# Chunk retention moved from its own stage into the pass that projects p and g_r

## The diff under test

The retention stage is gone. Its work for a chunk is done inside the tile of the pass that projects p and g_r, which takes the tiles in backward order (1, 0, 17, 16, ..., 2): k's transposes behind k-step 0, the scores behind step 2, the state's update behind step 3, the transposes of the chunk before behind step 5, the pooling of the chunk two before behind step 6, and the outputs behind the tile. The backward state is now the one carried; the forward states are scanned in pass 0 from the tiles of k and v while they are still in SBUF, and stored. p and g_r stay in SBUF, except 16 rows at both ends of each tile of p. Both halves of the tile's product have one PSUM buffer instead of two, and the split of the next tile uses one buffer in four pieces, each overwritten when TensorE is through with it. The decay tables are made in pass 0, stored and read back. The first-layer gates are loaded into their buffer after the pass instead of in it.

```diff
 RAMP = 2
-LAM_TILES = (3, 4, 5, 6, 7)
+LAM_TILES = (3, 4, 5)
 Q_SLOTS = 4
-KV_SLOTS = 4
-GR_SLOTS = 4
+PIECES = 4
 HB = 512
 
 
...
+ORDER = [CT - 1 - t for t in range(CT)] + [NT + CT - 1 - t for t in range(CT, NT)]
...
 MOD_SLOTS = 3
 MOD_LAST = 17
...
+        def pool_scan(e, m, j):
+
             if m == 0:
-                e.wait_ge(s_gate, 1)
+                e.wait_ge(s_set, 8)
+            ge(e, s_b_U, m - 1)
+            e.wait_ge(s_y, m + 1)
+            e.tensor_tensor(scan_k[j], by_head(y_out[:, j, 0:HB]), heads(k_dec[:, 0, :]), ALU.mult).then_inc(s_b_k, 1)
+
+        def pe_scan(e, m, j):
+
+            e.wait_ge(s_b_S, m + 1)
+            e.wait_ge(s_y2, m + 1)
             e.wait_ge(s_b_k, m + 1)
             for h in range(RH):
-                mm = e.matmul(back_U(j)[:, h, :], back_scaled(j)[:, h, :], x_in[:, j, HB + h * P:HB + (h + 1) * P],
+                mm = e.matmul(scan_U[:, h, :], scan_k[j][:, h, :], y_out[:, j, HB + h * P:HB + (h + 1) * P],
                               start=True, stop=True)
             mm.then_inc(s_b_U, 1)
 
-        def dve_back(e, m, j):
-
-            if has(m, 1, NT):
+        def dve_scan(e, m, j):
+
+            if m:
                 e.wait_ge(s_b_st[1 - j], 8 * (m + j))
             e.wait_ge(s_b_S, m + 1)
             e.wait_ge(s_b_U, m + 1)
             for h in range(RH):
-                ins = e.scalar_tensor_tensor(out=back_state(1 - j)[:, h, :], in0=back_state(j)[:, h, :],
-                                             scalar=c_dec[:, 1, h:h + 1], in1=back_U(j)[:, h, :],
+                ins = e.scalar_tensor_tensor(out=scan_state[1 - j][:, h, :], in0=scan_state[j][:, h, :],
+                                             scalar=c_dec[:, 0, h:h + 1], in1=scan_U[:, h, :],
                                              op0=ALU.mult, op1=ALU.add)
             ins.then_inc(s_b_S, 1)
...
+        def scan_steps(L):
+
+            return {1: [], 2: [0, 1]}.get(L, [L - 1] if L else [])
...
+                    if p == 0:
+                        for m in scan_steps(L):
+                            dve_scan(e, m, m % 2)
+                        dve_tables(e, L)
                     if short(p) and j == 0:
...
+                if p == 0 and k in (3, 6):
+                    steps = scan_steps(L)
+                    if k == 6 or len(steps) == 2:
+                        m = steps[-1 if k == 6 else 0]
+                        pe_scan(e, m, m % 2)
...
+        def sp_tables(e, L):
+
+            if L == 5:
+                e.dma_start(rel, A["rel"]).then_inc(s_rc, 16)
+            if L == 11:
+                e.wait_ge(s_rv, 2)
+                e.dma_start(dec_rows, A["dec_rows"]).then_inc(s_rc, 16)
+            if L == 15:
+                e.wait_ge(s_ra, 4)
+                e.dma_start(tables, gate_flat[:, 0:3 * HB]).then_inc(s_tab_st, 16)
+
+        def act_tables(e, L):
+
+            if L in (7, 8):
+                if L == 7:
+                    e.wait_ge(s_set, 17)
+                    e.wait_ge(s_rc, 16)
+                for h in (2 * (L - 7), 2 * (L - 7) + 1):
+                    for d in range(2):
+                        ins = e.activation(e_rel[:, d, h, :], rel[:, d, :], ACT.Exp, scale=log_g[:, d, h:h + 1])
...
+        def dve_tables(e, L):
+
+            if L == 9:
+                e.wait_ge(s_ra, 2)
+                e.tensor_tensor(decay_mask, e_rel[:, 0], rel[:, 2:3, :].to_broadcast([P, RH, P]), ALU.mult)
+                e.tensor_tensor(e_rel[:, 1], e_rel[:, 1], rel[:, 3:4, :].to_broadcast([P, RH, P]), ALU.mult)\
+                    .then_inc(s_rv, 1)
+                e.wait_ge(s_rv, 1)
+                e.tensor_tensor(decay_mask, decay_mask, e_rel[:, 1], ALU.add).then_inc(s_rv, 1)
...
+        def act_piece(e, L, q):
+
+            p, tile = piece_of(L)
+            if q == 0:
+                e.wait_ge(s_a_in[L % 2], 16 * (base(p, lambda r: is_load(r) and not r.get("own")) // 2 + tile // 2 + 1))
+            if L == 0:
+                e.wait_ge(s_cu, NU_C - PAIRS)
+            elif q < PIECES - 1:
+                e.wait_ge(s_mk, (PIECES - 1) * (L - 1) + q + 1)
+            else:
+                e.wait_ge(s_mm, 2 + base(MIX) + L)
+            ins = e.activation(piece(a_hi[1], q), piece(a_raw[:, L % 2], q), ACT.Copy)
+            ins.then_inc(s_mh if q < PIECES - 1 else s_hi, 1)
+
+        def dve_piece(e, L, q):
+
+            if q < PIECES - 1:
+                e.wait_ge(s_mh, (PIECES - 1) * L + q + 1)
+            else:
+                e.wait_ge(s_hi, base(MIX) + L + 1)
+            ins = e.tensor_tensor(piece(a_lo[1], q), piece(a_raw[:, L % 2], q), piece(a_hi[1], q), ALU.subtract)
+            ins.then_inc(s_ml if q < PIECES - 1 else s_split, 1)
+
+        def wait_piece(e, L, k):
+
+            q, within = divmod(k, KC // PIECES)
+            if within:
                 return
...
+        def store_edges(e, a):
+
+            e.wait_ge(s_y, base(MIX) + a + 1)
+            for side, first in enumerate((0, P - HALO)):
+                e.dma_start(p_edges[ORDER[a], side], p_own[first:first + HALO, a % 2, :]).then_inc(s_edge, 16)
+
+        def load_halo(e, a):
+
+            c = ORDER[a]
+            e.wait_ge(s_edge, 32 * min(a + 2, NT))
+            ge(e, s_f_dT, a - 1)
+            edge = EDGES.get(c, 0)
+            for side, (t, end) in enumerate(((c, 0) if edge == 1 else (c - 1, 1), (c, 1) if edge == 2 else (c + 1, 0))):
+                e.dma_start(halo_in[side * P // 2:(side + 1) * P // 2, a % 2, :],
+                            p_edges[t, end].rearrange("r (g c) -> (r g) c", g=PG)).then_inc(s_h_in[a % 2], 16)
+
...
+        def sp_mix(e):
+
+            e.wait_ge(s_cu, NU_C)
+            load_q(e, 1)
+            load_state(e, 1)
+            e.dma_start(pool_halo[:, :, :, :, :], A["pool_halo"]).then_inc(s_rc, 16)
+
+            def body(i, first, last):
+                for j in range(2):
+                    L = 2 * i + j
+                    if L:
+                        store_edges(e, L - 1)
+                        load_pg(e, L - 1)
+                    if has(L, 1, NT - 1):
+                        load_kv(e, L + 1)
+                        load_state(e, L + 1)
+                    if L >= 2:
+                        load_halo(e, L - 2)
+                    if has(L, 1, NT - 1):
+                        load_q(e, L + 1)
+                    for r, c in chunks_loaded(MIX, i, j):
+                        sp_weights(e, r, c)
+                    if L == 1:
+                        sp_gate_store(e)
+                    if L + 2 < NT:
+                        sp_load(e, MIX, L + 2, i + 1, j, False)
+                    else:
+                        sp_load(e, MIX + 1, j, 0, j, True)
+
+            pairs(MIX, body)
+            store_edges(e, NT - 1)
+            load_pg(e, NT - 1)
+            load_halo(e, NT - 2)
+            load_halo(e, NT - 1)
+
+        def act_mix(e):
+
...
+            def body(L):
+                if L:
+                    ge(e, s_f_mixr, L - 1)
+                    if L == 1:
+                        for j in range(2):
+                            e.wait_ge(s_cst[j], columns_stored(NU_C, j))
+                    e.wait_ge(s_mm, 2 + base(MIX) + L)
+                    e.activation(g_r[:, :], mix_y[:, 1, :], ACT.Silu).then_inc(s_y2, 1)
+                if L < NT:
+                    if L == 0:
+                        e.wait_ge(s_mod, MOD_COLUMNS)
+                    ge(e, s_f_sc, L)
+                    e.wait_ge(s_f_T, L + 1)
                     e.activation(kT[:, :, :], kT_ps, ACT.Copy).then_inc(s_f_qkT, 1)
...
+        def dve_pool(e, a):
+
+            ge(e, s_f_pst, 16 * a)
+            e.wait_ge(s_pg_in[a % 2], PG_FROM + 16 * (a // 2 + 1))
+            e.wait_ge(s_f_dT, a + 1)
+            e.tensor_tensor(mixT_p[:, :, :], dT_ps, pg_in[:, a % 2], ALU.mult).then_inc(s_f_mixp, 1)
...
+        def dve_mix(e):
+
+            e.memset(back_state[:, 0], 0.0).then_inc(s_f_S, 1)
+
+            def body(L, j):
+                if L:
+                    ge(e, s_f_dT, L - 2)
+                    ge(e, s_edge, 32 * (L - 2))
+                    if L == 1:
+                        for x in range(2):
+                            e.wait_ge(s_cst[x], columns_stored(NU_C, x))
+                    e.wait_ge(s_mm, 2 + base(MIX) + L)
+                    e.tensor_copy(p_own[:, 1 - j, :], mix_y[:, 0, :]).then_inc(s_y, 1)
+                    e.wait_ge(s_f_o, L)
                     e.tensor_reduce(head_sum[:, :], o_ps, AX.X, ALU.add).then_inc(s_f_sum, 1)
+                    e.wait_ge(s_f_sum, 2 * L - 1)
                     e.tensor_scalar(head_mean[:, :], head_sum[:, :], -1.0 / P, None, ALU.mult).then_inc(s_f_sum, 1)
+                    e.wait_ge(s_f_sum, 2 * L)
                     e.tensor_tensor(o_cent[:, :, :], o_ps, heads(head_mean[:, :]), ALU.add).then_inc(s_f_oc, 1)
+                    dve_piece(e, L, PIECES - 1)
+                    e.wait_ge(s_f_sq, L)
```

(212 more changed lines are left out.)

595 lines of the change are left out of this document (232 added, 363 removed).

## The program it belongs to

```python
def step(s, inp):                      # one chunk, one direction; backward: the same on flipped rows
    qc, kc, vc = inp
    sc = jnp.einsum('bhid,bhjd->bhij', qc, kc) * intra
    o = jnp.einsum('bhij,bhjv->bhiv', sc, vc) + jnp.einsum('bhid,bhdv->bhiv', qc * q_dec, s)
    s = s * c_dec + jnp.einsum('bhjd,bhjv->bhdv', kc * k_dec, vc)
    return s, o
...
q, k, v, g_r, p, g_p = jnp.split(h @ w_in, cut, axis=-1)
...
ret = from_heads(head_layernorm(o_f + o_b)) * jax.nn.silu(g_r)
pool = pool_mix(p, pool_w, pool_scale) * jax.nn.silu(g_p)
y = jnp.concatenate([ret, pool], axis=-1) @ w_out
```

## The kernel as it stood

| | before |
|---|---|
| time, median of 3 executions | 1724.28 us (1723.63 to 1805.44) |
| profiled execution | 1724.75 us, span of its slowest core 1722.9 us |
| PE busy | 1640.0 us, 95% of the span, 8366 matmuls |
| DVE busy | 901.3 us, 52% |
| ACT busy | 534.0 us, 31% |
| POOL busy | 588.1 us, 34% |
| chain that ended last | PE 78%, DMA 11%, DVE 4%, ACT 3% |
| DMA | 334.69 MB, mean 194 GB/s |
| mean granted TensorE clock | 0.983 on the slowest core |

### Profiler output for the unedited kernel

One profiled execution on the slowest core, in us unless ns is written; L12 is line 12 of the kernel. 1 busy time (PEld: TensorE's weight loads), 2 busy tenths in 40 slices (PEclk: granted clock), 3 DMA queues, 4 the chain that ended last, 5 costly groups with the idle time before them and its releaser, 6 DMA issues.

```text
span 1722.9 us, 21817 instructions; the slowest of 8 cores (1707.5 to 1722.9 us)
## 1 busy us (share of the span) xinstructions
PE 1640.0 (95%) x8366; PEld 1376.6 (80%) x8366; DVE 901.3 (52%) x1400; ACT 534.0 (31%) x885; POOL 588.1 (34%) x551
## 2 busy tenths in 40 slices
PE   6899999999989998888999999999999999789997
PEld 1788888888978887888788888888888888678886
DVE  5765544787413322677422224444445555479972
ACT  2433332111124111122222233233222223278872
POOL 0322222333212112565244451111123333058863
PEclk9899999999999999999999999999999999999999
DMA  9677767887665546999455544554545546866631
GB/s 290 200 224 227 222 194 201 222 223 198 201 193 194 173 169 190 286 306 324 144 169 167 164 153 162 156 171 148 165 128 183 183 153 223 237 210 215 225 128 50
DMA packets 197150, 334.69 MB, mean 194 GB/s; under 512 B 14749, under 2 KB 115509, under 8 KB 196917
## 3 DMA queue, kind: packets, MB, share of 16 engines
q1 hardware_dynamic: 191286, 321.75, 60.9%
q10 hardware_dynamic: 5184, 9.44, 1.4%
q0 software_dynamic: 576, 2.10, 0.4%
HBM read 227.84 MB, written 105.39 MB: 193 GB/s over the span
## 4 chain that ended last, share of the span: by engine, by line
PE 78%; DMA 11%; DVE 4%; ACT 3%; issue 2%; SPq 1%; POOL 1%; ACTq 0%; DVEq 0%; POOLq 0%
PE ps L1670 47%; PE ps L1920 19%; DMA qg_in<-qg 2%; PE ps L2585 2%; PE ps L2598 2%; PE ps L2586 2%; PE ps L2557 2%; DMA back_in<-back_st 1%; DMA mixT<-mixT_s 1%; DMA y_out<-in_w 1%; PE ps L1643 1%; ACT prob L2666 1%; PE ps L995 1%; DMA w_raw<-in_w 1%; DMA ada<-in_ada_shift 1%
## 5 line engine op out<-in xcount | busy, mean ns | idle before, releaser
L1670 PE MATMUL ps<-whi,a_all 128*128 128x512 f32 x2432 | 671.5, 394 | 11.5 <-ACT y_out L1423 4.5
L1670 PEld LDWEIGHTS ps<-whi,a_all 128*128 128x128 f32 x2432 | 455.8, 190 | 105.7 <-issue 13.7
L1670 PE MATMUL ps<-wlo,a_all 128*128 128x512 f32 x1216 | 377.2, 392 | 0.0
L1920 PE MATMUL ps<-a_all,whi 128*128 128x512 f32 (+1 forms) x1280 | 317.9, 369 | 0.2 <-DVE y_out L1997 0.2
L1670 PEld LDWEIGHTS ps<-wlo,a_all 128*128 128x128 f32 x1216 | 229.8, 189 | 48.9
L1920 PEld LDWEIGHTS ps<-a_all,whi 128*128 128x128 f32 x1280 | 227.6, 189 | 40.2 <-DVE y_out L1997 0.4
L1920 PE MATMUL ps<-a_all,wlo 128*128 128x512 f32 (+1 forms) x640 | 183.4, 368 | 0.0
L1410 ACT ACTIVATE a_all<-a_raw 128x1024 fp32r<-128x1024 f32 x76 | 80.2, 1055 | 243.8 <-DVE a_raw L1512 216.3
L1519 DVE TENSOR_TENSOR a_all<-a_raw,a_all 128x1024 fp32r<-128x1024 f32 x76 | 102.1, 1343 | 73.5 <-ACT a_all L1410 73.4
L1920 PEld LDWEIGHTS ps<-a_all,wlo 128*128 128x128 f32 x640 | 116.0, 189 | 20.0
L1264 POOL TENSOR_TENSOR wlo<-w_raw,whi 128x1024 fp32r<-128x1024 f32 (+1 forms) x48 | 112.3, 2340 | 48.0 <-ACT whi L1278 46.9
(11 more groups left out here) (202 smaller groups left out, 2158.4 us busy)
## 6 DMA issues: line engine op xcount, KB each, us to landing
w_raw<-in_w SPq DMA_DIRECT2D x60, 512.0 KB, 6.4
x_in_s<-in_x_all SPq DMA_DIRECT2D x36, 512.0 KB, 6.8
k_st<-kT SPq DMA_DIRECT2D x16, 1152.0 KB, 10.1
hT<-a_raw SPq DMA_DIRECT2D x34, 512.0 KB, 3.6
a_raw<-hT SPq DMA_DIRECT2D x64, 256.0 KB, 5.2
gate_post<-in_ada_wT SPq DMA_DIRECT2D x32, 512.0 KB, 6.1
kv<-y_out SPq DMA_DIRECT2D x18, 512.0 KB, 6.8
a_raw<-hT SPq DMA_DIRECT2D x18, 512.0 KB, 5.7
```

The lines of the kernel that those rows point to most:

```text
L1670: mm = e.matmul(y_ps[j][:, b, :], a[:, k, :], w[:, k, b * HB:(b + 1) * HB], start=(k == 0 and a is a_hi[j] and w is hi), stop=(k == KC - 1 ...
L1920: mm = e.matmul(y_ps[j][:, a, 0:nt * P].rearrange("p (t n) -> p t n", n=P), w[:, k, cols], a_all[:, 0:nt, x, k, :], start=(k == 0 and x == ...
```

## Measured

Change in run time: +1.7%.

The kernel became slower: 1753.45 us (1748.08 to 1757.93, 4 executions) against 1724.68 us. The ratio is 1.0168, with a 95% interval of 1.0125 to 1.021. The forecast was 1684 us, range 1670 to 1703. The profiled execution took 1756.6 us, its slowest core 1754.7 us.

A forecast was written before the change was run, and what follows sets the result against it. Where the change acts, TensorE's instruction stream was taken to bound the kernel. From 1724 us, 40 of holes and 6 for the scan's wait and clock go, 6 for edges are added: 1684 us, range 1670 to 1703.

The forecast's parts named there:

- the price of the state scan: Scan moving from pass 2 to pass 0: equal price, no gain, apart from the one wait that goes with it.
- The work of a chunk inside the pass: Merged pass: a chunk's 58 matmuls of 128x128, at 0.10 to 0.11 us apiece, cost 5.8 to 6.4 us.
- The tight circle: Merged tile: one operand buffer, one PSUM buffer, norm's chain; 3 us waits in 18 tiles, 54 us, would give 1738 us.
- The holes of the retention stage: Retention stage, 154.9 us for 18 chunks: about 40 us of TensorE holes go when its work moves into the pass.
- the scan's one wait: Pass 2: the scan's one wait of 5.0 us goes, with the lowered clock of 0.83 in that window: 6 us gained.
- the 112 forecast: Retention stage: TensorE's work of about 112 us moves into the pass.
- TensorE's time for the scan: Scan moved from pass 2 to pass 0: costs the same there as before, so no gain.
- The charge of 6 us for edges: Longer setup, first and last chunk, the later gate load and rare misses: 6 us added.

## Review

### Why the prediction was wrong

**The main cause.** The forecast was 1684 us; the changed kernel took 1753.45, and the kernel before 1724.68. The step that failed is the price of the state scan. It was to move from pass 2 to pass 0 "at equal price: no gain", as TensorE time alone, and the store of its states was put at nothing. VectorE may write a state only into a buffer whose store has landed, and the change issues that store behind another store that waits for VectorE. This makes a ring of VectorE, SyncE's queue and the landing: 15.2 us in the turn followed link by link, where a tile needs 12. Pass 0 grew from 182.1 to 245.9 us, and VectorE stood still for 104 us in it, waiting for these stores. With the same store issued one tile earlier, on one chip with the changed kernel, pass 0 took 199.3 us against 252.7 and the kernel 1696.0 and 1697.9 us against 1748.15; the kernel before took 1724.08. So the ring cost about 51 us, and it alone turned a gain of 27 us into a loss of 24. With the store left in its tile and only put ahead of the waiting one, pass 0 fell to 206 us on one core and 212 on the slowest (on the chip with lower clocks), though the stores took as long to land. So what decides is that the store stands behind the wait for the operand that VectorE makes between the two scan steps.

What could have shown it before: the diff has the new store behind the old ones in SyncE's pass body, and VectorE's step waits for the store of one state back. The kernel before had the same two buffers and the same wait for the backward states, but stored each a tile sooner, and its trace has no wait of VectorE for these stores in pass 2. From the diff:

```diff
+                        if L >= 2:
+                            sp_scan_store(e, L - 2)
...
-                        if not (first and j == 0):
-                            sp_back_store(e, L - 1, 1 - j)
```

The landing of a store of this size was in that trace too (DMA issues from 450 to 680 us; the last number is the median from issue to landing):

```profile
back_st<-x_sq SPq DMA_DIRECT2D x17, 256.0 KB, 5.8
```

In the turn followed above, landing was the longest link: 6.8 us for 256 KB, behind 1.6 MB issued in the 2.2 us before. The Trainium skill, "DMA: Bandwidth & Descriptors", section "Anatomy of one DMA — SWDGE (gpsimd) path", says of a DMA that GpSimd issues that its fixed part, about 2 us, is mostly the confirmation that the last byte is written, and that HBM makes it long. These stores are issued by SyncE, and no run here splits their 6.8 us into moving and confirmation.

**The work of a chunk inside the pass: nearly right.** Forecast was 5.8 to 6.4 us for a chunk's 58 matmuls and a merged tile of about 17 us. The tile took 17.48 us from the fifth on, with no wait of TensorE at all; less the 10.9 us of a tile of pass 2 before without its scan, a chunk costs 6.6 us, 0.2 us over the top of the forecast. The tight circle named as the danger (one PSUM buffer, one operand buffer in four pieces, the chain of the norm through three engines) fits. That danger was priced at 1738 us; the measured time also lies above the kernel before, but nothing of the loss came from there.

**The holes of the retention stage: right in kind.** Pass 2 and the retention stage took 374.1 us together before. They were to shrink by 40 us of holes, by the scan that leaves pass 2 (15 us at 0.9 us a tile), and by 6 us for the scan's one wait, 61 in all. They shrank by 50.6. The missing 10 us are the size of one wait at the first chunk: k and v were issued behind 1.5 MB of tables and came 10.3 us late. (At 6.6 us, 18 chunks cost about 7 us more than the 112 forecast; the poolings of the last two, about 2.4 us, moved into out0, and the rest must have come back in holes and low clock larger than forecast, which no run separates.) With k and v issued ahead of the tables, in a kernel with the earlier store, that wait was 3.4 us, and a wait of 3.1 us for q appeared.

**TensorE's time for the scan: right once the ring is open.** With the store one tile earlier, pass 0 is 17.2 us longer than before, where 17 scans at 0.9 us make 15.3.

**The charge of 6 us for edges: too small.** The wait for k and v (10.3 us) and out0 with v1 (6 to 11 us longer in two traces of the changed kernel) are both edges. Out0 takes in two poolings (about 1.2 us each), and at its third tile TensorE waited 5.3 us. The change loads the first-layer gates (1.5 MB) only after the merged pass: VectorE waited 10.3 us for them there, and the operand of that tile, issued behind them, came later still, 12.4 us after its issue. With the gates issued behind the operand, the operand took 5.7 us, VectorE still waited 10.7 us for the gates, and TensorE's wait did not shrink (1.9 to 5.6 us over the cores, 1.6 to 3.6 without). With the ring open (the store one tile earlier) the kernel stands at 1697 us, 13 above the forecast; the wait for k and v (9.6 us there) and out0 with v1 (7.6 us longer than before) make 17.2, where 6 had been charged, and the scan 2 more.

### What to carry to other kernels

When work moves into a pass that another engine already fills, follow each new buffer all the way round: who writes it, whose store must land before it is written again, and what stands ahead of that store in the issuing queue. Where the old kernel has a store of the same kind, keep its distance from the step that waits for it. If something ahead of it waits for the engine that will wait for the store, the turn is a sum of all its links, landing included, and if that exceeds the tile it sets the pass, though no engine is full (in pass 0 here TensorE was busy for 85% of the time, VectorE for 49%). Issue such a store as soon as its data exist, or ahead of any wait in that queue.

When TensorE's waits name engines that are half idle, read what those engines themselves waited for: here the list of TensorE named VectorE and GpSimd, and the list of VectorE named the store.

### What the runs showed of the hardware

On one of two chips, the granted clock in fully busy passes was lower for every kernel: with the store earlier, 0.94 in pass 0 on one core there and 0.99 on the other chip, with TensorE busy in nearly all of it both times. The same kernel took 1755 to 1779 us on the one and 1696 to 1698 on the other. These two chips differ more than this change is worth, so a kernel is compared only with one on its own chip; and where the clock differs between executions too, the length of a stage beside its clock tells more than the kernel's time.

A store of 256 KB took longer to land than to issue, and about as long wherever it stood: medians from issue to landing of 5.8 us in pass 2 of the kernel before (DMA engines 57% busy), and of 6.3 to 7.8 us in pass 0 of the changed kernel and of those with the store moved (59 to 73%).
